# Expert rows scaled as they leave the banks and added to h in memory by an accumulating scatter

**Profile.** One profiled execution on the slowest core, in us unless ns is written; L12 is line 12 of the kernel. 1 busy time (PEld: TensorE's weight loads), 2 busy tenths in 40 slices (PEclk: granted clock), 3 DMA queues, 4 the chain that ended last, 5 costly groups with the idle time before them and its releaser, 6 DMA issues. The chain is left out here.

```text
span 1580.0 us, 22773 instructions
## 1 busy us (share of the span) xinstructions
PE 1464.1 (93%) x7757; PEld 1260.9 (80%) x7757; DVE 1106.5 (70%) x1402; ACT 787.9 (50%) x1062; POOL 561.0 (36%) x363
## 2 busy tenths in 40 slices
PE   5999999989999999899999749999999999999955
PEld 3899999979999998688777537788888888888742
DVE  4588722257667666435362558999999999999946
ACT  5342222223333334344343318778777877777724
POOL 5423324444444443375543111623233321221101
PEclk8999999989999999899999759999999999999988
DMA  4123233234334335877554539999999999999857
GB/s 174 47 76 94 98 112 99 82 100 137 126 124 139 123 127 166 281 212 257 177 183 137 191 112 329 396 381 386 383 375 376 379 375 376 372 377 373 340 212 315
DMA packets 166659, 360.25 MB, mean 228 GB/s; under 512 B 20740, under 2 KB 50372, under 8 KB 166596
## 3 DMA queue, kind: packets, MB, share of 16 engines
q1 hardware_dynamic: 151028, 321.51, 57.0%
q0 software_dynamic: 15568, 37.87, 7.0%
HBM read 315.93 MB, written 59.64 MB: 238 GB/s over the span
## 5 line engine op out<-in xcount | busy, mean ns | idle before, releaser
L61 PE MATMUL bank<-xh,wh 128*128 128x352 f32 x864 | 289.2, 335 | 3.5 <-ACT raw L846 2.9
L63 PE MATMUL bank<-xh,wl 128*128 128x352 f32 x864 | 281.2, 325 | 0.0
L62 PE MATMUL bank<-xl,wh 128*128 128x352 f32 x864 | 280.8, 325 | 0.0
L1744 POOL DMA_INDIRECT scratch_picked<-yb,dst x32 | 92.2, 2881 | 244.9 <-DVE yb L1918 244.9
L1830 ACT CAST wg_h<-wg 128x1024 fp32r<-128x1024 f32 x124 | 131.3, 1059 | 92.4 <-PE bank L63 54.6
L61 PEld LDWEIGHTS bank<-xh,wh 128*128 128x128 f32 x864 | 165.3, 191 | 13.0 <-issue 10.8
L1924 DVE TENSOR_TENSOR wg_l<-wg,wg_h 128x1024 fp32r<-128x1024 f32 x128 | 156.3, 1221 | 24.3 <-ACT wu_h L1831 22.7
L62 PEld LDWEIGHTS bank<-xl,wh 128*128 128x128 f32 x864 | 165.6, 192 | 2.5 <-issue 1.9
L1585 POOL TENSOR_TENSOR wol<-wo,woh 128x1024 fp32r<-128x1024 f32 x48 | 120.2, 2516 | 128.8 <-ACT woh L924 128.6
L63 PEld LDWEIGHTS bank<-xh,wl 128*128 128x128 f32 x864 | 165.1, 191 | 0.0
L1925 DVE TENSOR_TENSOR wu_l<-wu,wu_h 128x1024 fp32r<-128x1024 f32 x128 | 155.8, 1217 | 0.0
(11 more groups left out here) (365 smaller groups left out, 3347.8 us busy)
## 6 DMA issues: line engine op xcount, KB each, us to landing
wg<-in_w_gate SPq DMA_DIRECT2D x128, 512.0 KB, 6.0
wu<-in_w_up SPq DMA_DIRECT2D x128, 512.0 KB, 11.3
wd<-in_w_down SPq DMA_DIRECT2D x128, 512.0 KB, 11.7
wo<-in_w_out SPq DMA_DIRECT2D x48, 512.0 KB, 4.7
w<-in_w_in_tiles SPq DMA_DIRECT2D x36, 512.0 KB, 3.8
yy<-scratch_picked SPq DMA_DIRECT2D x8, 1024.0 KB, 12.6
scratch_xb<-stage POOLq DMA_DIRECT2D x10, 512.0 KB, 4.0
xb<-scratch_xb SPq DMA_DIRECT2D x8, 640.0 KB, 3.9
```

What stands on the lines that cost most here:

```text
L61: nc.tensor.matmul(acc, lh, rh, start=start, stop=False)
L62: nc.tensor.matmul(acc, lh, rl, start=False, stop=False)
L63: return nc.tensor.matmul(acc, ll, rh, start=False, stop=stop)
L1744: pool.indirect_dma_start(out=S["picked"], out_offset=bass.IndirectOffsetOnAxis(ap=dst[:], axis=0), in_=yb[:], in_offset=None, bounds_chec ...
```

**Timings so far.**

| | us |
|---|---|
| median of 3 runs | 1586.06 |
| lowest and highest | 1583.53, 1587.24 |
| the profiled execution's own time | 1581.87 |
| its span in the profile | 1580.0 |

**Computes.**

```python
h = x + mix
h = h + hier_moe(rms_norm(h, norm_ffn_w), ...)      # each row goes to 2 of 32 experts
y = rms_norm(h, norm_final_w)

# in hier_moe, per block of up to 128 rows of one expert:
def expert_block(args):
    e, tok = args
    xb = x_pad[tok]
    hmid = jax.nn.silu(xb @ w_gate[e]) * (xb @ w_up[e])
    return hmid @ w_down[e]
out = out.reshape(n_rows, D_MODEL) * buf_w[:, None]          # buf_w: the gate of each row
y = jax.ops.segment_sum(out, buf_tok, num_segments=n_tok + 1)[:n_tok]
```

**Modification.**

- `picked` (2T rows of 1,024 values) is gone; `gates` (2T single values) takes its place in memory. After routing, GpSimd stores the gates there with four DMAs of single elements.
- For each block, GpSimd gathers the 128 gates into `g_row` with an indirect DMA, and VectorE multiplies by them when it unloads the banks.
- The scatter goes to `h` by row number, with `compute_op=ALU.add`. Two experts of one row lie in different blocks, and one scatter ends before the next begins.
- The early loads of h are gone. The end loads h alone after the last scatter, squares, and normalises; TensorE has no part in it.

```diff
+            gate_at[0] = links[0]          # after route(2); links of VectorE's own semaphore
+        S["dve_own"] = dve_own, gate_at[0]
...
-            sp.wait_ge(rows_ready, 1)
-            for j in range(FIRST):
-                sp.dma_start(S["h_final"][:, j, :], S["h"][j * P:(j + 1) * P, :]).then_inc(S["final_loaded"][j], 16)
-            sp.wait_ge(gu_split, m * 4 + 8)
-            for t in range(FIRST, NT + 1):
-                sp.dma_start(S["h_late"][0:rows_of(t), t - FIRST, :], S["h"][t * P:t * P + rows_of(t), :]).then_inc(S["final_loaded"][t], 16)
             sp.wait_ge(y_stored, m * 16 + 32)
...
             def scatter(i):
                 wait(pool, y_stored, i * 16)
-                then_own(pool, nc.gpsimd.tensor_copy(dst[:], of_row[:, 1, bass.ds(i, 1)]), dst_ready, i + 1)
+                then_own(pool, nc.gpsimd.tensor_copy(dst[:], of_row[:, 0, bass.ds(i, 1)]), dst_ready, i * 2 + 2)
                 pool.wait_ge(y_done, i * 2 + 2)
                 pool.sem_inc(holder, 1)
-                pool.indirect_dma_start(out=S["picked"], out_offset=bass.IndirectOffsetOnAxis(ap=dst[:], axis=0),
-                                        in_=yb[:], in_offset=None, bounds_check=2 * T - 1, oob_is_err=False).then_inc(y_stored, 16)
+                pool.indirect_dma_start(out=S["h"], out_offset=bass.IndirectOffsetOnAxis(ap=dst[:], axis=0),
+                                        in_=yb[:], in_offset=None, bounds_check=T - 1, oob_is_err=False, compute_op=ALU.add).then_inc(y_stored, 16)
+
+            def gather_gates(i):
+                wait(pool, gate_loaded, i * 16)
+                wait(pool, y_done, i * 2)
+                then_own(pool, nc.gpsimd.tensor_copy(slot[:], of_row[:, 1, bass.ds(i, 1)]), dst_ready, i * 2 + 1)
+                pool.sem_inc(holder, 1)
+                pool.indirect_dma_start(out=g_row[:], out_offset=None, in_=S["gates"],
+                                        in_offset=bass.IndirectOffsetOnAxis(ap=slot[:], axis=0),
+                                        bounds_check=2 * T - 1, oob_is_err=False).then_inc(gate_loaded, 16)
 
             gather(0)
+            pool.wait_ge(S["dve_own"][0], S["dve_own"][1])
+            for k in range(2):
+                dst_k = S["gates"][k * T:(k + 1) * T, 0]
+                pool.dma_start(dst_k[0:SEQ].rearrange("(t p) -> p t", p=P), S["gate"][:, 0:NT, k], allow_slow_non_contiguous=True).then_inc(gates_stored, 16)
+                pool.dma_start(dst_k[SEQ:T].unsqueeze(1), S["gate"][0:TS, NT, k:k + 1], allow_slow_non_contiguous=True).then_inc(gates_stored, 16)
             gather(1)
+            pool.wait_ge(gates_stored, 64)
+            gather_gates(0)
             gather(2)
             with pool.Fori(1, m + 1) as i:
                 gather(i + 2)
                 scatter(i - 1)
+                gather_gates(i)
             scatter(m)
+            gather_gates(m + 1)
             scatter(m + 1)
+            gather_gates(m + 2)
             scatter(m + 2)
...
             def unload_y(i):
                 wait(dve, y_stored, i * 16)
                 dve.wait_ge(down_used, i * 4 + 4)
+                dve.wait_ge(gate_loaded, i * 16 + 16)
                 for n in range(2):
-                    nc.vector.tensor_copy(yb[:, n * 512:(n + 1) * 512], bank[2 + n][:, :]).then_inc(y_done, 1)
+                    nc.vector.tensor_scalar(yb[:, n * 512:(n + 1) * 512], bank[2 + n][:, :], g_row[:], None, ALU.mult).then_inc(y_done, 1)
...
         # combine: SyncE
-            for t in (1, 0, 3, 2, 5, 4, 7, 6, 8):
+            for t in range(NT + 1):
                 r = rows_of(t)
-                sp.dma_start(yy[t][0:r], S["picked"].rearrange("(k t) d -> t k d", k=2)[t * P:t * P + r]).then_inc(loaded[t], 16)
+                sp.dma_start(h[t][0:r], S["h"][t * P:t * P + r]).then_inc(loaded[t], 16)
         # combine: TensorE's sums and VectorE's add() are gone; ScalarE and VectorE:
+                act.wait_ge(loaded[t], loaded_at[t])
+                then_own(act, nc.scalar.activation(junk[0:r, :], h[t][0:r, :], ACT.Square, accum_out=st[0:r, t, 0:1]), squared, t + 1)
+                nc.scalar.activation(st[0:r, t, 1:2], st[0:r, t, 0:1], ACT.Sqrt, bias=C["eps"][0:r, :], scale=1.0 / D).then_inc(rms, 1)
...
+                then_own(dve, nc.vector.reciprocal(st[0:r, t, 3:4], st[0:r, t, 1:2]), rinv, t + 1)
+                nc.vector.scalar_tensor_tensor(out=h[t][0:r, :], in0=h[t][0:r, :], scalar=st[0:r, t, 3:4], in1=w[0:r, :],
+                                               op0=ALU.mult, op1=ALU.mult).then_inc(out_ready, 1)
```

More of the change, by code:

```diff
@@ L285, in rows @@
             return slice(t * P, t * P + rows_of(t))
+        gate_at = [0]
         block = ctx.enter_context(nc.Block())
@@ L1438, in route @@
                 linked(nc.vector.tensor_tensor(S["gate"][:, tiles, :], r8[:, :, 3, 0:2], wide(r1[:, 5, :], 2), ALU.mult))
+                settle()
             def count(g):
@@ L1651, in experts @@
         of_row = own("of_row", [P, 2, MAXBLK], I32)
-        src, dst = own("src", [P, 1], I32), own("dst", [P, 1], I32)
+        src, dst, slot = own("src", [P, 1], I32), own("dst", [P, 1], I32), own("slot", [P, 1], I32)
+        g_row = own("g_row", [P, 1])
         act_g, hid, xg = at("act_g", 83968, [P, FF]), at("hid", 86016, [P, FF]), at("xg", 88064, [P, D])
@@ L1668, in experts @@
         down_high, down_split, down_used = sem("down_high"), sem("down_split"), sem("down_used")
+        gates_stored = sem("gates_stored")
         x_high, h_high = sem("xb_high"), sem("h_high")
@@ L1672, in experts @@
         hT_psum, hT_done = sem("hT_psum"), sem("hT_done")
-        y_done, y_stored = sem("y_done"), sem("y_stored")
+        y_done, y_stored, gate_loaded = sem("y_done"), sem("y_stored"), sem("gate_loaded")
         holder = C["holder"]
@@ L1725, in _ @@
             nc.gpsimd.memset(xg[:], 0.0).then_inc(zeroed, 1)
-            pool.wait_ge(zeroed, 1)
+            nc.gpsimd.memset(g_row[:], 0.0).then_inc(zeroed, 1)
+            pool.wait_ge(zeroed, 2)
             pool.wait_ge(rows_ready, 1)
@@ L1982, in combine @@
         at = S["at"]
-        yy = [at(f"yy{t}", 49152 + 8192 * t, [P, 2, D]) for t in range(NT + 1)]
-        h = [S["h_final"][:, t, :] if t < FIRST else S["h_late"][:, t - FIRST, :] for t in range(NT + 1)]
+        h = [at(f"h_all{t}", 49152 + 4096 * t, [P, D]) for t in range(NT + 1)]
         w = S["w_final"]
@@ L1987, in combine @@
         st = at("st_f", 126976, [P, NT + 1, 4])
-        diag = at("diag", 20480, [P, len(ON_PE), 2, P])
-        loaded, loaded_at = S["final_loaded"], [48, 32, 32, 32, 32, 32, 64, 32, 64]
+        loaded, loaded_at = S["final_loaded"], [32, 16, 16, 16, 16, 16, 32, 16, 32]
         out_stored = sem("out_stored")
-        part, summed, rms, rinv, out_ready = (sem(n) for n in ("part", "summed", "rms", "rinv", "out_ready"))
-        diag_ready, pe_summed, act_own = sem("diag_ready"), sem("pe_summed"), sem("act_own_f")
-        on_dve = [t for t in range(NT + 1) if t not in ON_PE]
+        squared, rms, rinv, out_ready = (sem(n) for n in ("squared", "rms", "rinv", "out_ready"))
         block = ctx.enter_context(nc.Block())
@@ L2011, in _ @@
             pool.wait_ge(out_stored, 16 * (NT + 1))
[L2013 to L2026, removed]
@@ L2028, in _ @@
         @block.scalar
         def _(act):
[L2030 to L2034, removed]
             for t in range(NT + 1):
                 r = rows_of(t)
[L2038 to L2048, removed]
@@ L2062, in norm @@
-            def norm(t):
+            dve.wait_ge(S["final_loaded"][0], 32)
+            for t in range(NT + 1):
                 r = rows_of(t)
@@ L2092 @@
     "z": (T, D), "xb": (T, D + GROUPS * NSTATE), "bct": (2 * GROUPS * NSTATE, T), "uT": (D, T), "v": (T, D), "yT": (D, T),
-    "h": (T, D), "hn": (T, D), "picked": (2 * T, D),
+    "h": (T, D), "hn": (T, D), "gates": (2 * T, 1),
 }
```

**Effect.** Change in run time: +2.0%.

| | us |
|---|---|
| after, median of 4 runs (lowest, highest) | 1616.95 (1610.19, 1621.47) |
| before, median of 4 runs | 1585.88 |
| ratio, with its 95% interval | 1.0197 [1.0171, 1.0222] |
| profiled execution after, its span | 1621.47, 1619.7 |

The change makes the kernel 31 us slower. A ratio is taken over the runs within 1.5% of their kernel's fastest. The profiled execution is 4.5 us above the median of its kernel, and the front, which the change hardly touches, ran 5.6 us longer in it, so its parts are read with that in mind.

A forecast was written before the change was run, and what follows sets the result against it. TensorE, VectorE and DMA were taken as full together in the expert stage. End −19, loop +6, stores +3, landing +2 gave −8 to −10 us, taken as −12: 1574 us, range 1560 to 1600.

The forecast's parts named there:

- What bounds the stage: Expert stage: TensorE busy all the time, VectorE 98%, DMA share 1.02 at 381 GB/s, full together, about 2% spare transfer rate.
- The price of reading h: Accumulating scatter in the expert stage: reads 0.27 MB more per block, 4%, a little over the spare rate; 6 us.
- The stores of the gates: Start of the expert stage: single-element gate stores sit ahead of a row gather; 3 us.
- The gathers of the gates: Each expert block: they add small packets, within the stage's 6 us; some microseconds more stay hidden in a block.
- The end: After the last scatter: loading and normalising h alone ends 19 us earlier; the last scatter's longer landing gives 2 us back.
- The sum: Whole kernel: −19 + 6 + 3 + 2 = −8 to −10 us, taken as −12 us because the loop's 6 may be nothing.
- The other side: Expert blocks: accumulating packets hold DMA engines over twice a plain row's time; 32 us, about 1600 us; slower given 0.28.

**Why the prediction was wrong.**

The prediction was 1574 us, in a range from 1560 to 1600; measured were 1616.95 us. The main cause in the changed kernel is the accumulate, which loads DMA engines that are already full in the expert stage. With the accumulate alone on the new end the kernel took 1602.5 us, and with neither accumulate nor gates 1569.6 us; that is 32.9 us, and a block of 19.02 us in place of 17.85. The 25 blocks from the seventh row transposes on took 474.2 us with the accumulate alone and 475.3 us with the whole change, so in that part the gates add nothing to it. But the accumulate is not the only thing that is enough: the gates' transfers with a plain scatter, which lacks the add, took 1619.7 us, by another mechanism, told below.

- **What bounds the stage.** The prediction named TensorE, VectorE and the DMA engines as full together. That was right: with neither part most blocks take 17.7 us, in which TensorE has no gap, at a DMA share of 102%.
- **The price of reading h, put at 6 us.** This is the step that failed. The prediction took the difference between two windows, 381 and 387 GB/s, as 2% of spare rate, and charged only what the 4% of additional bytes had above it. Even by that sum 2% of 32 blocks of 18.3 us is about 12 us, not 6. And there was nothing to spare: 0.26 MB more per block as a plain load in the weights' shape lengthened the block by 0.8 us, which is about the whole 4%, and the kernel by 18.6 us, three times the forecast. The accumulate, which adds about the same bytes by what it computes, cost 32.9 us; the counter of bytes read from memory rose by 8.1 MB with the plain load and not at all with the add. By the queue's records it added 0.6 us of engine time per block to 1.25 us, half as much again for a queue in which half of the rows became accumulating ones, and the block grew by 1.17 us. ScalarE's waits for weights doubled, from 44.5 to 99.8 us in 400 us, and TensorE's matmuls waited 18.7 us for VectorE in place of 0.6 us. Why the block grew by half a microsecond more than the queue's records show stays open: the engines were 99% busy in that stage, against 102% with neither part.
- **The stores of the gates, put at 3 us.** They cost 8.2 us (1610.7 us with the stores, 1602.5 us without). In the 10 us after the first row transposes the engines moved 95 GB/s with the 2,112 single elements, where 361 GB/s had flowed, and the next rows came 6.7 us later than before.
- **The gathers of the gates, priced at their packets.** The prediction set the landing times of 8.5 and 7.2 us against a block of 18.3 us and held that even some microseconds more would stay hidden. It did not look at the issues: GpSimd issues three transfers per block in place of two, and the profile before already has issues of 7.4 us beside those of 1.0 us. With gates and a plain scatter the kernel took 1619.7 us, 50.1 us over the kernel with neither. In the same execution 12 blocks took 17.7 us each, with no issue above 5.2 us until the last of them, and 16 took 20.2 us once two issues in every other block took 7.4 and 7.6 us, with the DMA engines only 92% busy. TensorE then waits for rows and VectorE for gates. Issuing the gates' gather ahead of the scatter moved the long issue to the gather of rows and won nothing (1648.1 us). With all but two of the gathered gates put out of bounds, three of four runs still took 1626.3 to 1649.2 us, though the small records did not fall, and one took 1583.5 us. Beside the accumulate the gathers cost only 6.2 us: the changed kernel's issues of 7 to 8 us end by 1101 us, and later none is longer than 5.8 us. What ends them was not tried.
- **The end, put at −19 us and 2 us back.** The new end alone gave 16.6 us (1569.6 against 1586.2 us). From the first load to the end it is 25.3 us after and 42.7 us before. The mechanism and nearly the size were right. From the last row transposes to the end the accumulate takes back more than the 2 us: that part is 69.6 us with neither add nor gates and 74.2 us with the add alone.
- **The sum.** Taken one after another on the runs, the parts are −16.6 for the end, +32.9 for the accumulate, +8.2 for the stores and +6.2 for the gathers, 30.7 us in all. In the other order the gates come to +50.1 and the accumulate on top of them to −2.7 us. So they are no independent prices: each lengthens a block by itself, and with both the kernel is no slower than with the gates alone. Taking out the accumulate alone gained nothing. The prediction also went from its sum of −8 to −10 us to −12 us because the loop's cost "may well be nothing"; that step had no row behind it.
- **The other side.** The prediction's strongest way to a slower kernel was the accumulate holding the engines for more than twice a plain row's time, a block 1 us longer, 32 us in all, 1600 us. The accumulate alone did nearly that, with 1.17 us a block and 1602.5 us; by the queue's records an accumulating row costs about twice a plain one, if a gathered and a scattered row cost the same. The gates came on top, and the range had no room for them.

The long issues bear on a rule. GPSIMD Engine Reference, section Specifications, in the Trainium skill, says that GpSimd's interfaces to the buffer are shared with VectorE, with contention where a VectorE instruction has two inputs there. The trace with gates and a plain scatter agrees in part: the issue of 7.42 us at 1254.90 us falls in a stretch in which VectorE works without pause, mostly on subtractions of two such tiles, and the one of 7.58 us behind it ends 0.9 us after the last of these subtractions. But an issue of 1.75 us at 1278.13 us ran beside the same subtractions, so the rule alone doesn't say which issues are long. SBUF — State Buffer, section Who interferes with whom, in the Trainium skill, infers that such subtractions leave the writing of descriptors alone; no run here took them away, so the cause of the long issues was not tried and is open.

**What to carry to other kernels.**

A stage in which two or three resources are full together has no free part: read what an addition asks of each, and take its price from a stage that is as full, not from the best rate in some window. Look at the issues of an engine as well as at the transfers: GpSimd's took 1.0 to 8.0 us here, and with one more per block rows and gates could come late. Two additions that each lengthen a stage need not add up, so undoing one of them alone can show nothing (1619.7 against 1616.95 us here). An end that saves 17 us once doesn't pay for a microsecond in each of some 30 blocks.

**What the runs showed of the hardware.**

- A row that a DMA adds to memory costs more than a row that it writes: 0.6 us of engine time more per block of 66 rows by the records, 1.17 us by the clock. A plain load of about the same bytes took 0.7 us and 0.8 us.
- 0.26 MB into 64 partitions as 4 KB rows held the engines 2.2 us, and into 128 partitions as 2 KB pieces 0.7 us; the kernels took 1638.9 and 1588.2 us. SBUF — State Buffer, section Door 1: The DMA port swizzle, in the Trainium skill, says that partitions 0 to 63 lie behind half of the ports. The runs agree in direction, but the ratio is three, not two, and the two loads differ in the length of their pieces too.
- The same program can fall into different rhythms. With gates and a plain scatter, runs lay between 1599.0 and 1624.3 us, with the gathers' rows left out between 1583.5 and 1649.2 us, while the runs of each kernel without the gates' gathers stayed within 8 us of each other.
- A wait of TensorE also costs clock. In the kernel with gates and a plain scatter the eight row transposes took 1.04 us where TensorE had been busy, and up to 1.97 us after a wait of 3.26 us, with the granted clock at 1.00 in the first and 0.50 in the second, the lower of its two levels, 1.2 in place of 2.4 GHz:

```profile
1217.71 1.04 PE L1785 MATMUL bank<-ident,xg 128*128 128x128 f32 x8
...
1238.84 1.97 PE L1785 MATMUL bank<-ident,xg 128*128 128x128 f32 x8 [3.26 <-DMA xg<-scratch_hn,src]
```
